# Row sums of a modulation divided between two stages, and the up-weights' units set apart in the orders of three engines

**Trace summary.** One profiled execution on the slowest core, in us unless ns is written; L12 is line 12 of the kernel. 1 busy time (PEld: TensorE's weight loads), 2 busy tenths in 40 slices (PEclk: granted clock), 3 DMA queues, 4 the chain that ended last, 5 costly groups with the idle time before them and its releaser, 6 DMA issues.

```text
span 1155.0 us, 15889 instructions
## 1 busy us (share of the span) xinstructions
PE 1128.8 (98%) x5973; PEld 916.6 (79%) x5973; DVE 794.1 (69%) x1154; ACT 530.8 (46%) x888; POOL 68.8 (6%) x59
## 2 busy tenths in 40 slices
PE   7999999998999999999999999999999999999997
PEld 6877776697888877788798886678988888888886
DVE  6786567778798888874778334857765637547735
ACT  7755344544543642544541112854555345445431
POOL 0000000000000100100000002500000000000000
PEclk9999999999999999999999999999999999999999
DMA  9412211237878799653425221025356465455301
GB/s 314 138 57 74 74 38 56 74 134 224 227 233 251 229 304 285 192 137 94 159 70 183 82 73 44 24 93 180 82 160 161 120 166 153 110 146 145 110 1 73
DMA packets 90765, 157.94 MB, mean 137 GB/s; under 512 B 7202, under 2 KB 40002, under 8 KB 90690
## 3 DMA queue, kind: packets, MB, share of 16 engines
q1 hardware_dynamic: 75106, 123.24, 32.2%
q0 software_dynamic: 9792, 18.88, 9.7%
q10 hardware_dynamic: 5792, 14.83, 3.9%
HBM read 153.99 MB, written 2.14 MB: 135 GB/s over the span
## 4 chain that ended last, share of the span: by engine, by line
PE 70%; DVE 16%; DMA 6%; issue 4%; ACT 3%; SPq 0%; ACTq 0%; DVEq 0%
PE gemm L1452 14%; PE gemm L1454 14%; PE gemm L1453 14%; DVE junk L2379 4%; DMA wm<-in_w_mod_turned 4%; PE gemm L1809 3%; PE gemm L1811 3%; PE gemm L1810 3%; DVE w_lo L2403 2%; DMA raw_u<-in_w_up 2%; PE gemm L1510 2%; PE aux L1700 1%; PE gemm L1740 1%; PE aux L1959 1%; PE aux L1809 1%
## 5 line engine op out<-in xcount | busy, mean ns | idle before, releaser
L1452 PE MATMUL gemm<-xt_hi,w_hi 128*128 128x512 f32 (+1 forms) x704 | 255.1, 362 | 3.5 <-DVE x L2462 3.2
L1454 PE MATMUL gemm<-xt_hi,w_lo 128*128 128x512 f32 (+1 forms) x704 | 254.2, 361 | 0.0
L1453 PE MATMUL gemm<-xt_lo,w_hi 128*128 128x512 f32 (+1 forms) x704 | 254.0, 361 | 0.0
L1452 PEld LDWEIGHTS gemm<-xt_hi,w_hi 128*128 128x128 f32 x704 | 133.1, 189 | 24.7 <-issue 4.2
L1454 PEld LDWEIGHTS gemm<-xt_hi,w_lo 128*128 128x128 f32 x704 | 133.0, 189 | 20.2
L1453 PEld LDWEIGHTS gemm<-xt_lo,w_hi 128*128 128x128 f32 x704 | 133.1, 189 | 20.0
L1206 ACT ACTIVATE h<-gemm 128x512 f32<-128x512 f32 x64 | 38.1, 595 | 168.6 <-PE gemm L1454 152.6
L2394 DVE TENSOR_TENSOR w_lo<-raw_u,w_hi 128x1024 fp32r<-128x1024 f32 x56 | 66.8, 1220 | 66.4 <-ACT w_hi L1162 66.2
L1809 PE MATMUL gemm<-w_hi,part_hi 128*128 128x512 f32 x240 | 93.5, 390 | 0.9 <-issue 0.9
L1810 PE MATMUL gemm<-w_lo,part_hi 128*128 128x512 f32 x240 | 93.4, 389 | 0.0
L1811 PE MATMUL gemm<-w_hi,part_lo 128*128 128x512 f32 x240 | 93.4, 389 | 0.0
(11 more groups left out here) (308 smaller groups left out, 2119.2 us busy)
## 6 DMA issues: line engine op xcount, KB each, us to landing
wm<-in_w_mod_turned SPq DMA_DIRECT2D x46, 512.0 KB, 4.8
w_raw<-in_w_in SPq DMA_DIRECT2D x31, 512.0 KB, 4.9
raw_u<-in_w_up SPq DMA_DIRECT2D x28, 512.0 KB, 5.2
raw_u<-in_w_mlp_in SPq DMA_DIRECT2D x28, 512.0 KB, 3.8
raw_x<-in_w_down POOLq DMA_DIRECT2D x18, 512.0 KB, 8.4
raw_x<-in_w_mlp_out POOLq DMA_DIRECT2D x18, 512.0 KB, 7.3
w_raw<-in_w_out SPq DMA_DIRECT2D x16, 512.0 KB, 3.8
raw_y<-in_w_down SPq DMA_DIRECT2D x16, 512.0 KB, 6.6
```

Of the source, the lines that this page charges most:

```text
L1452: pe.matmul(bank, lh, rh, start=(k == 0), stop=False)
L1453: pe.matmul(bank, lh, rl, start=False, stop=False)
L1454: mm = pe.matmul(bank, ll, rh, start=False, stop=(k == KT - 1))
```

**Starting point.**

| what | value |
|---|---|
| median of 3 runs | 1157.91 us (1157.7 to 1160.4) |
| profiled execution: its time, its span | 1156.93 us, 1155.0 us |
| TensorE matmul busy | 1128.8 us, 98% |
| VectorE busy | 794.1 us, 69% |
| ScalarE busy | 530.8 us, 46% |
| mean granted TensorE clock | 0.997 |
| bytes moved | 157.94 MB, mean 137 GB/s |

**Computes.**

```python
x = x + jnp.einsum('bse,ed->bsd', mixed, w_out)              # first block
hn = rmsnorm(x, mlp_norm_g)
hid = jnp.square(jax.nn.relu(jnp.einsum('bsd,df->bsf', hn, w_up)))
x = x + jnp.einsum('bsf,fd->bsd', hid, w_down)
...
mod_x = (jax.nn.silu(c) @ w_mod[l] + b_mod[l])[:, None, :]   # second block, w_mod 1024 x 6144
mod_c = jax.nn.silu(c_ctx) @ w_mod[l] + b_mod[l]             # only its first 2048 columns are used
sh1, sc1, gt1, sh2, sc2, gt2 = jnp.split(mod_x, N_MOD, axis=-1)
h_x = _modulate(x, g_pre_mix[l], sh1, sc1)
h_c = _modulate(ctx, g_pre_mix[l], csh1, csc1)
u_x, q_x, k_x, v_x = _project(h_x, w_in[l])
u_c, q_c, k_c, v_c = _project(h_c, w_in[l])
...
x = x + gt1 * _rmsnorm(mix_x, g_post_mix[l])
y_x = _sq_relu_mlp(_modulate(x, g_pre_mlp[l], sh2, sc2), w_mlp_in[l], w_mlp_out[l])
x = x + gt2 * _rmsnorm(y_x, g_post_mlp[l])
```

**Modification.** The sums are divided. 40 of them (`c`'s first 24 tiles and the context's 16) stay in the first MLP, at new places; the other 24 stand in the second block's projections, behind the evictions that `MOD_LATE` names, with three tile buffers and a copy of `c` of their own. SyncE loads their tiles between the slabs of `w_in_2` and `w_out_2`, and writes the 24 sums to memory itself; ScalarE waits for that ahead of the MLP's shift and scale. In both MLPs the splits of unit 0 of the next chunk stand behind those of p5 and p2, unit 1 behind the sum `s2` on VectorE, and unit 2 behind the split of p3; SyncE's loads are put in that order. In chunk 0, `second_sum` follows `part_low` of p1.

```diff
-MOD_AFTER = (("s2", 1), ("+p2", 1), ("p6w", 1), ("p6", 1), ("s4", 1), ("u2", 2), ("p4w", 1), ("p4", 1), ("+p6", 1),
-             ("p3w", 1), ("p3", 1), ("+p4", 2), ("p1w", 2), ("p1", 1), ("s3", 1), ("+p3", 1), ("p7w", 1), ("p7", 1),
-             ("u3", 1), ("u0", 1))
-MOD_FIRST = (("top", 2), ("p1w", 3), ("u2", 4), ("p1", 1), ("s3", 1), ("p7w", 1), ("p7", 1), ("u3", 1), ("u0", 1))
+MOD_LATE = (("q1", 3), ("q2", 3), ("k0", 2), ("k1", 3), ("k2", 3), ("k3", 1), ("c0", 1), ("c1", 1), ("c2", 1),
+            ("v0", 3), ("v1", 3))
+MOD_AFTER = (("s2", 1), ("+p2", 0), ("p6w", 0), ("p6", 1), ("s4", 0), ("p4w", 1), ("p4", 1), ("+p6", 0),
+             ("p3w", 1), ("u2", 1), ("p3", 1), ("+p4", 1), ("p1w", 0), ("p1", 1), ("s3", 0), ("+p3", 0), ("p7w", 1),
+             ("p7", 0), ("u3", 0), ("p5w", 0))
+MOD_FIRST = (("top", 2), ("p1w", 2), ("u2", 2), ("p1", 1), ("s3", 1), ("p7w", 1), ("p7", 1), ("u3", 1), ("p5w", 1))
...
@@ SyncE, mlp_loads
                     if i:
+                        mods(i, "s2")
                         up_half(b, i, 2)
-                        mods(i, "s2")
-                        mods(i, "p6")
-                        mods(i, "u2")
-                        up_half(b, i, 3)
-                        mods(i, "p4w")
+                        mods(i, "s4")
                         if i < FAST:
                             load_b11(b, i)
-                            mods(i, "p3w")
+                            mods(i, "+p6")
                             load_b22(b, i)
...
+                        mods(i, "p3w")
+                        up_half(b, i, 3)
...
                         up_half(b, i + 1, 0)
-                        mods(i, "u0")
-                        up_half(b, i + 1, 1)
+                        mods(i, "p5w")
                         if i + 1 < FAST:
                             load_b12(b, i + 1)
...
+                        up_half(b, i + 1, 1)
@@ SyncE, block 2
+            late_load(2)
-            for j, c0 in ((1, 512), (2, 1024), (3, 1536)):
+            for j, c0 in ((1, 512), (2, 1024)):
                 slab(SLAB_IN2 + j, t["w_in_2"], c0, NC)
-            for j in range(N_OUT):
-                slab(SLAB_OUT2 + j, t["w_out_2"], j * NC, NC)
+            sp.wait_ge(pool_done, 4)
+            sp.dma_start(c_late[:], c_rows[0:D].partition_broadcast(P)).then_inc(c_loaded, 16)
+            late_load(1)
+            slab(SLAB_IN2 + 3, t["w_in_2"], 1536, NC)
+            late_upto("q2")
+            slab(SLAB_OUT2, t["w_out_2"], 0, NC)
+            late_upto("c2")
+            slab(SLAB_OUT2 + 1, t["w_out_2"], NC, NC)
+            late_upto("v1")
+            sp.wait_ge(mod_rowed, 2)
+            sp.dma_start(mods[EARLY_SUMS * P:MOD_SUMS * P].rearrange("(u p) -> p u", p=P), late_sum[:],
+                         allow_slow_non_contiguous=True).then_inc(rows_stored, 16)
@@ ScalarE
                         part_high(b, i - 1, "p2")
-                        up_high(b, i, 1, [0])
                         part_high(b, i - 1, "p5")
-                        up_high(b, i, 1, [1])
                     relu_2(b, i, 0)
                     if i:
+                        up_high(b, i, 1)
...
-                    up_high(b, i, 2)
...
                         down_high(b, i - 1, "p3")
+                    up_high(b, i, 2)
...
-                        up_high(b, i + 1, 0)
                         down_high(b, i, "p5")
                         down_high(b, i, "p2")
+                        up_high(b, i + 1, 0)
...
+            act.wait_ge(rows_stored, 48)
             load(mlp_scale[:], mod(0, 4), tail_loaded)
@@ VectorE
+            def late_modulation(name):
+                first, late_done[0] = late_done[0], late_sums(name)
+                for e in range(first, late_done[0]):
+                    u = mod_tile(e)
+                    w = wm_late[mod_slot(u)]
+                    if e == EARLY_SUMS:
+                        dve.wait_ge(c_loaded, 48)
+                    dve.wait_ge(wm_loaded[mod_slot(u)], 16 * mod_count(u))
+                    dve.wait_ge(wm_used, e)
+                    dve.tensor_tensor_reduce(w[:], w[:], c_late[:], 1.0, 0.0, ALU.mult, ALU.add,
+                                             late_sum[:, u - EARLY_TILES:u - EARLY_TILES + 1]).then_inc(wm_used, 1)
...
-                        up_low(b, i, 1, [0])
                         part_low(b, i - 1, "p5")
-                        up_low(b, i, 1, [1])
                         h_sum(b, i - 1, "s2")
                         mods(i, "s2")
+                        up_low(b, i, 1)
...
-                        second_sum(b, i)
+                        if i:
+                            second_sum(b, i)
                         part_low(b, i, "p1")
+                        if i == 0:
+                            second_sum(b, i)
...
-                        up_low(b, i + 1, 0)
-                        mods(i, "u0")
                         down_low(b, i, "p5")
+                        mods(i, "p5w")
                         add_product(b, i, "p7")
                         down_low(b, i, "p2")
+                        up_low(b, i + 1, 0)
...
+                late_modulation(f"k{j}")
```

More of the change, by code:

```diff
@@ L105 @@
 MOD_SUMS = MOD_TILES + CTX_TILES
-MOD_AFTER = (("s2", 1), ("+p2", 1), ("p6w", 1), ("p6", 1), ("s4", 1), ("u2", 2), ("p4w", 1), ("p4", 1), ("+p6", 1),
-             ("p3w", 1), ("p3", 1), ("+p4", 2), ("p1w", 2), ("p1", 1), ("s3", 1), ("+p3", 1), ("p7w", 1), ("p7", 1),
-             ("u3", 1), ("u0", 1))
-MOD_FIRST = (("top", 2), ("p1w", 3), ("u2", 4), ("p1", 1), ("s3", 1), ("p7w", 1), ("p7", 1), ("u3", 1), ("u0", 1))
+EARLY_TILES = 3 * KT
+EARLY_SUMS = EARLY_TILES + CTX_TILES
+LATE_TILES = MOD_TILES - EARLY_TILES
+MOD_LATE = (("q1", 3), ("q2", 3), ("k0", 2), ("k1", 3), ("k2", 3), ("k3", 1), ("c0", 1), ("c1", 1), ("c2", 1),
[4 more added lines that the diff above has]
+MOD_FIRST = (("top", 2), ("p1w", 2), ("u2", 2), ("p1", 1), ("s3", 1), ("p7w", 1), ("p7", 1), ("u3", 1), ("p5w", 1))
 def mod_sums(i, name):
@@ L118, in mod_sums, with late_sums @@
             if (j, e) == (i, name):
-                return min(n, MOD_SUMS)
+                return min(n, EARLY_SUMS)
+def late_sums(name):
+    names = [e for e, k in MOD_LATE]
+    return EARLY_SUMS + sum(k for e, k in MOD_LATE[:names.index(name) + 1])
 def mod_tile(e):
@@ L471, in build @@
         gain2 = at("gain2", [P, D], F32, E)
-        mod_sum = at("mod_sum", [P, MOD_SUMS], F32, E + 16 * K)
-        mod_row = at("mod_row", [MOD_SUMS, P], F32, E + 16 * K + 256)
+        mod_sum = at("mod_sum", [P, EARLY_SUMS], F32, E + 16896)
+        mod_row = at("mod_row", [EARLY_SUMS, P], F32, E + 17056)
+        late_sum = at("late_sum", [P, LATE_TILES], F32, E + 17568)
+        late_bias = at("late_bias", [P, LATE_TILES], F32, E + 17664)
+        wm_late = [at("wm_late0", [P, D], F32, E + 12800), at("wm_late1", [P, D], F32, T + 4 * K),
+                   at("wm_late2", [P, D], F32, E + 8704)]
+        c_late = at("c_late", [P, D], F32, T)
         mod_gain = at("mod_gain", [P, D], F32, E)
@@ L482, in build @@
         fin_gain = at("fin_gain", [P, D], F32, E + 4 * K)
-        assert E + 17 * K <= nc.sbuf_usable_end, (E, nc.sbuf_usable_end)
+        assert E + 17760 <= nc.sbuf_usable_end, (E, nc.sbuf_usable_end)
         mods = nc.dram_tensor("mods", (MOD_SUMS * P,), F32, kind="Internal").ap()
@@ L716, in wm_upto @@
             def wm_upto(i, name):
-                while wm_next[0] < MOD_TILES and mod_end(mod_before(wm_next[0])) <= mod_sums(i, name):
+                while wm_next[0] < EARLY_TILES and mod_end(mod_before(wm_next[0])) <= mod_sums(i, name):
                     u = wm_next[0]
@@ L722, in wm_upto, with late_load, late_upto @@
                     wm_next[0] += 1
+            late_next = [EARLY_TILES]
+            def late_load(n):
+                for u in range(late_next[0], late_next[0] + n):
+                    if u < EARLY_TILES + 2:
+                        sp.wait_ge(M1.down_lo, PLAIN_UNITS + 4 + 2)
+                    elif u == EARLY_TILES + 2:
+                        sp.wait_ge(pool_done, 4)
+                    else:
+                        sp.wait_ge(wm_used, mod_end(mod_before(u)))
+                    sp.dma_start(wm_late[mod_slot(u)][:], t["w_mod_turned"][u]).then_inc(wm_loaded[mod_slot(u)], 16)
+                late_next[0] += n
+            def late_upto(name):
+                late_load(min(late_sums(name) - EARLY_SUMS + 3 + EARLY_TILES, MOD_TILES) - late_next[0])
             def mlp_loads(b):
@@ L727, in mlp_loads @@
                     if i:
+                        mods(i, "s2")
                         up_half(b, i, 2)
-                        mods(i, "s2")
-                        mods(i, "p6")
-                        mods(i, "u2")
-                        up_half(b, i, 3)
-                        mods(i, "p4w")
+                        mods(i, "s4")
                         if i < FAST:
                             load_b11(b, i)
-                            mods(i, "p3w")
```

(68 more changed lines are left out.)

**Forecast.** The prediction took TensorE, busy for 98% of the span, as the bound: 1157.9 us, less 8.5 won in the first MLP, plus 0.5 for late tiles and slab loads, about 1150 us, range 1146.5 to 1155.5.

**Outcome.** Run time went down by 1.1%.

The changed kernel takes 1146.76 us (median of 4 runs, 1146.3 to 1147.4) beside 1159.16 us for the kernel before on the same chip (4 runs, 1157.7 to 1160.7). The ratio is 0.9893, with an interval of 0.9876 to 0.9910: 1.07% faster. The profiled execution took 1146.67 us, with a span of 1144.8 us. That is 10.2 us less than the span of before, whose profiled execution of 1156.93 us was one of its faster ones.

The account below looks back on a forecast made before the run.

Parts of the forecast that it names:

- What bounds the kernel: Whole kernel: TensorE, busy for 98% of the span, sets the end; about 9.8 us of its lost time can be won.
- The sum: Whole kernel: 1157.9 us, less 8.5 of the 9.8 us lost in the first MLP, plus 0.5, gives about 1150.
- VectorE's 29 us or the 12.6 MB: First MLP: moving 24 sums of 1.22 us takes 29 us of VectorE and 12.6 MB of loads out of it.
- The first low parts: First MLP at 270 us: three sums and the second sum leave their way, over TensorE's wait of 3.25 us.
- Unit 1 no longer waiting for its load: First MLP: VectorE stops standing still before unit 1's low part while its load waits behind other tiles; no separate size.
- The price in the projections, 0.5 us: Second block's projections: VectorE has room for the 29 us; late tiles and pushed-back slab loads are allowed 0.5 us.
- The feared way to a slower kernel: Projections and second MLP: late tiles and later splits cost 12 us, about 1161.5 us; chance 0.07 for slower by over 0.3%.

**Why the prediction was right, and where it was not.**

**The main cause.** The kernel became 1.07% faster because 24 loads of 512 KB (12.6 MB) with their sums, and three sums ahead of the first down-product, left the places in the first MLP where TensorE had to wait for what came behind them. The loads weigh most. With those 24 loads cut to 8 KB, and VectorE's sums all kept, the kernel took 1151.2 us against 1158.5, and no stall was left in the MLP's third chunk. With only three sums of 1.22 us put off in the first chunk it took 1153.2 us, 5.3 less; its trace is 3.5 us shorter, nearly all of it the stall of 3.4 us at the first down-product, which was gone. The two parts touch different stalls. The 7.3 us of the one by medians and the 3.5 us of the other by trace add up to the 10.8 us by which TensorE's first MLP became shorter; with medians of kernels whose runs spread over several microseconds, that they meet it so closely is partly luck.

**What bounds the kernel: right.** It was said that TensorE sets the end and that only its missing matmuls in the first MLP can be won. The stretch from 400 to 500 us went from 214 and 201 matmuls in 50 us to 222 and 223, the second MLP stayed at 222.

**The sum: its terms right, its total small.** 9.8 us of lost time were counted in the first MLP, 8.5 of them expected back, and 0.5 us charged for the projections: a gain of 8.0 us. By the two traces TensorE's first MLP became 10.8 us shorter and the span 10.2; by the medians the gain was 12.4 us, and the measured 1146.76 us lies only 0.3 us above the lower end of the stated range. The count left out the 50 us from 350, with a gap of 0.91 us, and the share expected back was too careful: no gap was left in the first MLP. It also rested on one execution, and at 1156.93 us a fast one: the kernel before spreads over 5.7 us in 12 runs, the one after over 1.1 us in 4. Where the slower executions lose their further 2 us is in no trace, so that the range still held them owes something to luck.

**What is relieved, VectorE's 29 us or the 12.6 MB: not chosen.** The prediction named both. Without the 24 loads VectorE was busy for 49.90 of 50 us and TensorE never stopped there. With the 24 sums cut short and the loads kept, in a stretch where VectorE was busy for 1.92 of 10 us, TensorE stopped for 2.5 us behind a 15 us load of weights. So a VectorE busy for over 90% was no bottleneck by itself, and the loads were needed for the stalls. But the short sums took 5.7 us off the median too, against 6.7 without the loads and 7.3 with thin ones, and the times alone don't tell these apart: work and loads piled up, and removing either gave most of it back. By which way the bytes acted, late tiles or slow or late weight loads, stays open.

**The first low parts: right.** It was expected that TensorE no longer waits for the first low parts once three row sums and the MLP's `second_sum` leave their way. With three row sums put off alone, the stall of 3.4 us was gone; moving `second_sum` was not needed.

**Unit 1 no longer waiting for its load: wrong.** It was expected that VectorE no longer stands still there, so that the new orders win part of the time. With the 24 sums moved and the old orders kept, the kernel took 1146.8 us, as with both. With the new orders and all sums in the first MLP it took 1163.9 us, 4.9 us more than before. The new orders change the time by nothing measurable beside the moved sums, and cost time where all the loads stay.

**The price in the projections, 0.5 us: nothing.** The projections' start and a copy near their end both came 10.2 us sooner. Tiles did come late: VectorE stood still for them there for 9.7 us, in seven waits of up to 3.6 us, and TensorE did not stop. The feared way to a slower kernel, evictions and splits held up in the projections and stalls in the second MLP, did not come.

**A rule that bears on it.** The Trainium skill, page "DMA: Bandwidth & Descriptors", section "Issuing engines are not separate DMA queues", says that loads issued from different engines run on the same 16 DMA engines. The trace agrees: GpSimd's accumulating loads took 9.7 us in the median beside SyncE's 24 tile loads, 7.8 us beside the same 24 cut to 8 KB, and 6.4 us beside the 7 of the changed kernel.

**What to carry to other kernels.**

Before you move work away from a busy engine, ask which of its two costs is on the path, its own time or the bytes that it reads. Cut each in place and look: a short operation with its full load, and a full operation with a thin load. Read the traces beside the times, because a cut on one side also changes the rhythm of the other; here both cuts won most of the time, and only the traces showed which stalls stayed. When background work is spread by count of operations, spread its bytes too; here two sums shared a tile in the first half and none in the second, and 6.9 of the 10.3 us of stalls and lowered clock stood in the second. A spread by bytes was not run. An order that was tuned around a crowded queue is worth measuring alone: it can be idle weight, or worse.

**What the runs showed of the hardware.**

A stall can cost more than its length, and not always. In the traces of these runs' first MLPs TensorE has ten gaps of 2.6 to 4.4 us between the starts of two matmuls. Behind seven of them the next 24 matmuls took 6.7 to 6.9 us from the first start to the last instead of 5.2, with a granted clock of 0.83 in the 10 us slice (the lower of the two levels, 1.2 GHz, for part of the slice, and 2.4 GHz for the rest); behind three they took 5.3, at 1.00. The length doesn't sort them: gaps of 2.68, 2.78 and 2.82 us were followed by the fall, gaps of 3.38, 3.64 and 3.65 us were not. The same stall in front of the first down-product went both ways. In the kernel before, the matmuls behind it go at full pace:

```profile
276.71 0.47 PE L1809 MATMUL aux<-w_hi,part_hi 128*128 128x512 f32 x1 [3.25 <-DVE part_lo L2418]
277.01 0.40 PE L1810 MATMUL aux<-w_lo,part_hi 128*128 128x512 f32 x1
277.25 0.40 PE L1811 MATMUL aux<-w_hi,part_lo 128*128 128x512 f32 x1
```

In the kernel with the last 24 loads left out, whose program is the same up to there, these are the rows:

```profile
276.67 0.77 PE L1809 MATMUL aux<-w_hi,part_hi 128*128 128x512 f32 x1 [3.24 <-DVE part_lo L2418]
277.24 0.63 PE L1810 MATMUL aux<-w_lo,part_hi 128*128 128x512 f32 x1
277.66 0.63 PE L1811 MATMUL aux<-w_hi,part_lo 128*128 128x512 f32 x1
```

The starts settle at 0.43 us apart there instead of 0.23, after a stall of the same length. This goes with the scatter of the times: the kernels with such stalls spread over 1.6 to 5.7 us in 4 to 12 runs, and the two without any over 1.1 and 0.3 us in 4 each. That the clock makes all of that scatter was not shown.
